# Squares added on the vector engine before their column sum, and three weight panels transferred ahead of two caches

### Which function is being tuned?

```python
def rmsnorm(x, g):
    xf = x.astype(jnp.float32)
    y = xf * lax.rsqrt(jnp.mean(xf * xf, axis=-1, keepdims=True) + EPS)
    return (y * g.astype(jnp.float32)).astype(x.dtype)
...
# memory keys: (mem @ w_xkv) by heads of 256, rmsnorm(k, p['xk_norm'])
    q = rmsnorm((hn @ p['w_xq']).reshape(B, L, X_HEADS, X_HEAD_DIM), p['xq_norm']) * (X_HEAD_DIM ** -0.5)
...
    mix, ... = parallel_mixer(rmsnorm(x, p['norm_mix']), pos, past_kv, s0_re, s0_im, p)
    h = x + mix
    h = h + cross_attention(rmsnorm(h, p['norm_x']), mkv, p)
    f, new_conv = conv_ffn(rmsnorm(h, p['norm_ffn']), conv_buf, p)
    return h + f, ...
```

### Which lines change?

The squares of h (8 tiles, twice: after O and after XO) are added up tile by tile on VectorE into the first of them, and TensorE takes one column sum of the result; the two tiles of squares of each head's cross query and of each head's memory key are added in the same way, and one column sum is left for each head. SyncE issues the first three w_xq panels ahead of the cached memory, its mask and the convolution state; the waits for the outputs of keys and values move up with them.

```diff
         sp.wait_ge(a_tr, G)
         sp.dma_start(hT[:], I["x_rows"]).then_inc(h_ld, 16)
         weights(MORE_SLOTS_FROM - 1, MORE_SLOTS_FROM)
+        sp.wait_ge(k_st, 16 * 5)
+        sp.wait_ge(v_st, 16 * 3)
         sp.wait_ge(a_x, 6)
         sp.wait_ge(m_x, 2)
+        weights(MORE_SLOTS_FROM, MORE_SLOTS_FROM + MORE)
         sp.dma_start(CMK[:], I["cache_mem_k"]).then_inc(cm_ld, 16)
         sp.dma_start(CMV[:], I["cache_mem_v"]).then_inc(cm_ld, 16)
         sp.dma_start(xmask[:], I["xmask"]).then_inc(cm_ld, 16)
         sp.dma_start(cst[:], I["conv_state"]).then_inc(cst_ld, 16)
-
-        sp.wait_ge(k_st, 16 * 5)
-        sp.wait_ge(v_st, 16 * 3)
-        weights(MORE_SLOTS_FROM, len(PANELS))
+        weights(MORE_SLOTS_FROM + MORE, len(PANELS))
...
+        def add_key_squares(j):
+
+            dve.wait_ge(ev_a, ACT_TO[unit_of("MK", 2 * j + 1) + 1])
+            nc.vector.tensor_tensor(SQM[:, 2 * j], SQM[:, 2 * j], SQM[:, 2 * j + 1], ALU.add).then_inc(k2_add, 1)
+
         dve.wait_ge(a_ld, 16)
+        add_key_squares(0)
         masked(0)
         gate()
         memory_norm(0)
+        add_key_squares(1)
         copy_p(0)
         memory_norm(1)
...
+        add_key_squares(2)
         masked(1)
         memory_norm(2)
+        add_key_squares(3)
         copy_p(1)
...
                 nc.vector.tensor_scalar(XB[:, n], hT[:, n], col(gain, n), None, ALU.mult).then_inc(n_n, 1)
+                if n > 1:
+                    add_square(kind, n - 1)
+            add_square(kind, KT - 1)
+
+        def add_square(kind, n):
+
+            s = 0 if kind == "O" else 1
+            dve.wait_ge(n_sq, KT * s + n + 1)
+            if n > 1 or s:
+                dve.wait_ge(n_add, (KT - 1) * s + n - 1)
+            nc.vector.tensor_tensor(sqh[:, 0], sqh[:, 0], sqh[:, n], ALU.add).then_inc(n_add, 1)
...
+        def add_query_squares(j):
+
+            dve.wait_ge(ev_a, ACT_TO[unit_of("XQ", 2 * j + 1) + 1])
+            nc.vector.tensor_tensor(zxq[:, j % 2, 0], zxq[:, j % 2, 0], zxq[:, j % 2, 1], ALU.add).then_inc(q2_add, 1)
+
         dve.wait_ge(qxm0, 1)
+        add_query_squares(0)
         for j in range(X):
+            if j < X - 1:
+                add_query_squares(j + 1)
             r = rs[:, j % 2, 0:ROWS]
...
-            column_sums(bank[7][:, 0:NMEM], SQM[:, 2 * j:2 * j + 2], k2_st)
+            pe.wait_ge(k2_add, j + 1)
+            column_sums(bank[7][:, 0:NMEM], SQM[:, 2 * j:2 * j + 1], k2_st)
...
-        def square_sum(n, k):
-
-            pe.wait_ge(n_sq, KT * n + k + 1)
-            ins = nc.tensor.matmul(bank[7][:, 0:ROWS], ones[:], sqh[:, k], start=k == 0, stop=k == KT - 1)
-            if k == KT - 1:
-                ins.then_inc(n_st, 1)
-
-        def project(n, kind):
+        def square_sum(n):
+
+            pe.wait_ge(n_add, (KT - 1) * (n + 1))
+            nc.tensor.matmul(bank[7][:, 0:ROWS], ones[:], sqh[:, 0], start=True, stop=True).then_inc(n_st, 1)
+
+        def project(kind):
 
             for k in range(KT):
                 main(unit_of(kind, k), range(6) if kind == "O" and k < MM else range(KT))
-                if k:
-                    square_sum(n, k - 1)
...
-            column_sums(bank[6 + j % 2][:, 0:ROWS], zxq[:, j % 2], q2_st)
+            pe.wait_ge(q2_add, j + 1)
+            column_sums(bank[6 + j % 2][:, 0:ROWS], zxq[:, j % 2, 0:1], q2_st)
```

More of the change, by code:

```diff
@@ L365, in build @@
     mk_st = sem("mk_st")
-    h_ld, n_sq, n_st, n_rt, n_n = sem("h_ld"), sem("n_sq"), sem("n_st"), sem("n_rt"), sem("n_n")
+    h_ld, n_sq, n_add, n_st, n_rt, n_n = (sem(n) for n in ("h_ld", "n_sq", "n_add", "n_st", "n_rt", "n_n"))
+    k2_add, q2_add = sem("k2_add"), sem("q2_add")
     q2_st, q2_v, q2_rt, q2_n, qxm0 = (sem(n) for n in ("q2_st", "q2_v", "q2_rt", "q2_n", "qxm0"))
@@ L1850, in _ @@
         pe.wait_ge(m_x, 2)
-        def square_sum(n, k):
-            pe.wait_ge(n_sq, KT * n + k + 1)
-            ins = nc.tensor.matmul(bank[7][:, 0:ROWS], ones[:], sqh[:, k], start=k == 0, stop=k == KT - 1)
-            if k == KT - 1:
-                ins.then_inc(n_st, 1)
-        def project(n, kind):
+        def square_sum(n):
+            pe.wait_ge(n_add, (KT - 1) * (n + 1))
+            nc.tensor.matmul(bank[7][:, 0:ROWS], ones[:], sqh[:, 0], start=True, stop=True).then_inc(n_st, 1)
+        def project(kind):
             for k in range(KT):
                 main(unit_of(kind, k), range(6) if kind == "O" and k < MM else range(KT))
-                if k:
-                    square_sum(n, k - 1)
-        project(0, "O")
+        project("O")
         def query_sums(j):
@@ L1875, in _ @@
             if j == 0:
-                square_sum(0, KT - 1)
+                square_sum(0)
             main(unit_of("XQ", 2 * j + 1))
@@ L1942, in _ @@
         pe.wait_ge(xm_x, 3)
-        project(1, "XO")
+        project("XO")
         for n in range(2 * NF):
@@ L1947, in _ @@
             if n == 0:
-                square_sum(1, KT - 1)
+                square_sum(1)
         for n in range(KT):
```

### What did one profiled run look like?

How to read it: one execution, slowest core, us unless ns; L and a number is a source line. 1 busy time by engine, 2 the same in 40 slices (tenths; PEclk the granted TensorE clock), 3 DMA queues, 4 the chain that set the end, 5 groups by cost and what they waited for, 6 DMA issues and landing times.

```text
span 496.6 us, 8969 instructions; the slowest of 8 cores (491.1 to 496.6 us)
## 1 busy us (share of the span) xinstructions
PE 478.5 (96%) x3606; PEld 429.6 (87%) x3606; DVE 270.5 (54%) x820; ACT 143.3 (29%) x352; POOL 74.2 (15%) x122
## 2 busy tenths in 40 slices
PE   5979999999999899999999999899999999999998
PEld 5856699899768878788877889897899999999997
DVE  0697998980028559685357333136126777776000
ACT  2322214201223121144634272124315323232000
POOL 0561005995022100500000000000000000000000
PEclk9799999999999999999999999899999999999999
DMA  6993020020023422584943338999367999965681
GB/s 170 296 318 134 1 86 2 0 84 1 7 80 100 34 84 88 106 192 150 297 164 96 93 123 220 322 333 334 100 237 247 289 288 298 277 212 183 241 288 40
DMA packets 18121, 82.11 MB, mean 165 GB/s; under 512 B 2476, under 2 KB 7452, under 8 KB 10880
## 3 DMA queue, kind: packets, MB, share of 16 engines
q1 hardware_dynamic: 16976, 79.76, 50.2%
q0 software_dynamic: 1104, 1.78, 3.2%
HBM read 79.22 MB, written 1.72 MB: 163 GB/s over the span
## 4 chain that ended last, share of the span: by engine, by line
PE 53%; DVE 6%; DMA 4%; ACT 3%; issue 1%; POOL 1%; SPq 0%; DVEq 0%; ACTq 0%
PE pair L1514 43%; DMA W<-in_w_xq 3%; DVE rs L1007 1%; DMA TZ<-MZ 1%; PE pair L1526 1%; POOL TZ L575 1%; PE pair L1915 1%; PE pair L1603 1%; PE pair L1767 1%; PE pair L1718 1%; PE pair L1887 1%; ACT L627 1%; PE pair L1638 0%; PE pair L1854 0%; ACT Sn L852 0%
## 5 line engine op out<-in xcount | busy, mean ns | idle before, releaser
L1514 PE MATMUL pair<-XB,W 128*128 128x134 f32 x832 | 97.9, 279 | 2.1 <-DMA W<-in_w_xq 2.1
L1514 PEld LDWEIGHTS pair<-XB,W 128*128 128x128 f32 x832 | 97.3, 192 | 2.3 <-DMA W<-in_w_xq 2.3
L1514 PE MATMUL pair<-W,XW 128*128 128x256 f32 x368 | 88.9, 400 | 0.0
L1514 PEld LDWEIGHTS pair<-W,XW 128*128 128x128 f32 x368 | 85.9, 315 | 1.9 <-issue 0.4
L1514 PE MATMUL pair<-XW,W 128*128 128x134 f32 (+5 forms) x288 | 66.9, 386 | 2.7 <-DVE XW L996 2.7
L1514 PEld LDWEIGHTS pair<-XW,W 128*128 128x128 f32 x288 | 47.4, 190 | 20.4 <-issue 5.5
L1007 DVE RECIPROCAL rs<-rs 128x134 f32<-128x134 f32 (+5 forms) x18 | 31.9, 1773 | 48.4 <-ACT rs L627 48.3
L1514 PE MATMUL pair<-A,W 128*128 128x134 f32 x352 | 40.5, 277 | 0.0
L1514 PEld LDWEIGHTS pair<-A,W 128*128 128x128 f32 x352 | 40.4, 189 | 0.0
L960 ACT ACTIVATE cv<-UB,cols 128x134 f32<-128x134 f32 x44 | 21.8, 499 | 52.1 <-DVE UB L1404 43.1
L1514 PE MATMUL pair<-XA,W 128*128 128x134 f32 x256 | 31.8, 278 | 0.0
(11 more groups left out here) (343 smaller groups left out, 636.6 us busy)
## 6 DMA issues: line engine op xcount, KB each, us to landing
W<-in_w_up SPq DMA_DIRECT2D x22, 1024.0 KB, 6.2
W<-in_w_down SPq DMA_DIRECT2D x16, 704.0 KB, 5.4
W<-in_w_in SPq DMA_DIRECT2D x10, 1024.0 KB, 6.0
W<-in_w_xkv SPq DMA_DIRECT2D x8, 1024.0 KB, 13.1
XW<-in_xw SPq DMA_DIRECT2D x4, 1028.0 KB, 14.1
W<-in_w_out SPq DMA_DIRECT2D x4, 1024.0 KB, 6.4
W<-in_w_xq SPq DMA_DIRECT2D x4, 1024.0 KB, 19.6
W<-in_w_xo SPq DMA_DIRECT2D x4, 1024.0 KB, 19.0
```

The lines of the kernel that those rows point to most:

```text
L1514: ins = nc.tensor.matmul(out, *pairs[k], start=k == (6 if early else 0), stop=k == (5 if early else len(pairs) - 1))
```

### How fast was the old version?

| | |
|---|---|
| time, median of 2 runs | 500.34 us (500.04 to 500.65) |
| time of the profiled execution | 498.39 us |
| its span on the slowest core (all cores 491.1 to 496.6) | 496.6 us |
| PE busy | 478.5 us (96%) |
| VectorE (DVE) busy | 270.5 us (54%) |
| ScalarE (ACT) busy | 143.3 us (29%) |
| granted clock of TensorE, 300 to 316 us | 1.00 |
| granted clock, 316 to 320 us | 0.83 |
| granted clock, 320 to 337 us | 0.94 |
| share of the DMA engines busy, 300 to 316 us | 0.97 |
| the same, 320 to 337 us | 1.00 |
| VectorE busy in the 40 us from 400 to 440 us | 30.96 us |

### What happened to the run time?

Run time went down by 0.93%.

The change takes 0.93% off: 496.04 us (median of 11 runs) against 500.36 us (median of 10), ratio 0.9907 with a 95% interval of 0.9888 to 0.9927. In some executions of any of these kernels the cores of one die run at a lower clock and the time is longer; every ratio is formed from the other executions alone, so it is not the quotient of the two medians, and where too few of those were left there is none. The ratio times 500.36 us is a gain of 4.7 us (3.6 to 5.6), clear of the noise and under 2%. The profiled execution took 493.83 us, its slowest core 492.0 us; the eight cores have 487.7 to 492.0 us, on average 489.8 us, where before they had 491.1 to 496.6, on average 494.2 us.

The account below looks back on a forecast made before the run. The prediction took TensorE, busy for 96% of the span, as the bound. Gains of 4.3 + 1.8 + 2.1 + 1.4 = 9.6 us less 1.7 us of waits left 7.9 us: 492.3 us, range 489.4 to 496.3.

Parts of the forecast that it names:

- The sums of h: Squares of h: 14 column sums go (16 become 2) at 0.24 us each, with the additions on VectorE hidden.
- The memory keys: Column sums of the memory keys: four matmuls of 256 columns go at 0.45 us each, gaining 1.8 us.
- The cross queries: Cross queries: four column sums go at 0.24 us each; the last sum waits some 0.7 us for eviction and addition.
- The wait for the first panel and the clock behind it: Start of the cross queries: 2.1 us of waiting for w_xq goes, and 1.4 us of slow first unit.
- The fourth panel behind the caches: Cross queries: the fourth w_xq panel lands no sooner while TensorE comes 4 to 5 us sooner; 1 us allowed.
- The strongest way to the other side: Late panels, clock dips and waits on VectorE at every sum give back over 9.6 us, ending at 502 us.

### Why was the prediction right in the outcome and too high in the gain?

Forecast: 492.3 us within 489.4 to 496.3, most likely no change beyond 2%. Measured: 496.04 us, a gain of 4.7 us where 8.0 were forecast (7.9 by its terms). Direction and range held, the range with 0.3 us to spare; the gain was forecast too large by 3.3 us, because the memory keys and the first panel's wait were priced too high.

**Main cause.** The gain has two sources. First, three w_xq panels ahead of the cached memory: alone this gave a ratio of 0.9949, 2.5 us, since on every core the cross queries then begin without waiting for their first panel (2.12 us in the trace of before, on the core that sets the time). Second, 14 column sums of h fewer: 1.6 us around the output projection (16.6 to 15.0 us from it to the cross queries) and 1.6 us around the second projection (140.1 to 138.5 us from it to the end). The first 1.6 us come only together with the new order: with the sums of h alone, in the old order, the wait for the panel grew to as much as 3.8 us and from the output projection to the end of the cross queries nothing was gained. These two changes without the rest gave 0.9898 (0.9864 to 0.9931), the whole change 0.9907 (0.9888 to 0.9927). What the additions for keys and queries bring besides can't be seen in the times, and is 0.2 to 0.3 us in the traces.

**The sums of h, forecast 3.4 us (14 x 0.24): right.** 3.2 us in the traces. The price of a matmul was taken from 24 of them in 5.92 us, which is 0.25 us and partly at a lowered clock; on a core without the dip they took 5.67 us, 0.24 us each. The additions are hidden, as was said: TensorE has a unit of 1.8 us to do before it takes the one sum that is left, and that sum has no idle time before it.

**The memory keys, forecast 1.8 us: the step that failed.** The forecast took the four matmuls removed at their full price and set no wait against them. With the additions for the keys alone the kernel took 499.15 us, ratio 1.0007 (0.9987 to 1.0027), and 0.17 us was left in the trace. The first two sums gave 0.50 us of the 0.9 taken out of them. Behind the third, a chain over VectorE decides when TensorE goes on: a reciprocal of 1.75 us, two products of 0.88 us in all, and a copy. It did so in the kernel before as well, where TensorE waited 0.31 us for that copy, so the matmuls removed beside it gained nothing. The fourth addition was put into this chain, ahead of the copy: it made it 0.33 us longer, and TensorE now waits 0.90 us for the addition instead. Transposes of the attention scores, which TensorE reached sooner, waited 0.25 us for ScalarE, where the core read of before had no wait.

**The cross queries, forecast 0.96 us less a wait of 0.7: nearly.** The last sum waited 0.74 us for its addition in the whole change, and 0.97 us where only the order and the queries were changed; there 0.1 us was left of the gain (17.1 to 17.0 us).

**The wait for the first panel and the clock behind it, forecast 2.1 + 1.4 us: right in kind, too large.** Both were read on the slowest core of one execution; the order alone gave 2.5 us, and 1.9 us on the average of the eight cores. In the trace of before only that core had a slow stretch behind the wait (18.9 us for the cross queries against 17.2 on the other seven). That the time loses both terms in full only when the slowest core is also one with a dip fits these numbers, but was not tested by itself.

**The fourth panel behind the caches, allowance of 1 us: right in size, with some luck.** The kind of wait was foreseen, but its size was not worked out. It was 1.54 us on the slowest core; six cores waited 0.4 to 1.5 us, two did not, and the average cost was 0.6 us. With that panel moved ahead too, no core waited, and the ratio was 0.9884 (0.9838 to 0.9930).

The sum with measured terms: order 2.5, h 3.2, keys 0.2, queries 0.1, less some 1 us for the fourth panel (between its 0.6 us on average and 1.6 us on the slowest core): 5.0 us, against 4.7 measured (3.6 to 5.6). The strongest way to the other side, a wait at every sum and panel with a falling clock each time, came true in part: TensorE waits for the fourth addition of the keys, for the last one of the queries and for the fourth panel. The clock did not fall behind the longest of them: after the wait of 1.54 us the granted clock was 1.00, and two units took 3.94 us where the two before the wait took 3.83.

### What carries over to other kernels?

Work taken off a bound engine is worth its time only if what it used to cover is ready sooner as well: look for what the engine will reach early, and for the place in the other engine's queue where the replacement stands. A short wait in the trace of before is the sign: 0.31 us of TensorE's time showed that a chain over VectorE ended last behind the memory keys. There the matmuls removed were worth nothing, and an addition put into that chain cost 0.33 us, while fourteen additions whose result TensorE takes only after a whole unit of other work were free. Removing work just ahead of a transfer that is late moves nothing; put the transfer first, then remove the work.

### What did the hardware show?

**Transfers in flight land about in the order of issue.** The cached keys took 9.0 us to land when issued first, on the slowest core before, and 17.4 us when issued behind three panels of 1 MB, on the slowest core after. The DMA engines were 97 to 100% busy from 300 to 337 us before; after, they were 86% busy from 300 to 315 us and 100% from there to 328 us. In the same two traces the four w_xq panels went from 19.6 to 12.7 us in the median. The Trainium skill, page "DMA: Bandwidth & Descriptors", section "Queues, rings and completion order", says that the transfers issued by SyncE share one ring on each DMA engine and that its descriptors are taken in ring order. The trace agrees, with the numbers above. 1 MB takes some 3 us of the stream (an estimate from 334 GB/s from 320 to 337 us before), so what is put ahead delays a transfer by about that for each megabyte: the cached keys by 8.4 us for three panels.

**A wait costs more than its length on some cores only.** Seven cores of before, with waits of 0.4 to 1.7 us, and five of the kernel with h alone, with 0.5 to 2.3 us, showed no slower stretch behind them (the kernel with h alone is the one with the squares of h added and the old transfer order); a wait of 2.12 us on one core of before and waits of 3.4 to 3.8 us on three cores with h alone were each followed by a slower stretch, on one of them with the granted clock at 0.50, that is 1.2 GHz. The Trainium skill, page "TensorE: Matmul & The Clock Gate", section "What's actually happening", names 1.2 and 2.4 GHz as the two states of the clock and idleness as what lets it fall; the trace agrees with the level of 0.50 and with the idle stretch ahead of it. Why one core dips behind 2.1 us and another not behind 2.3 us stays open here. So does a dip without a wait: on core 4 of before the granted clock was 0.57 from 252 to 256 us, though TensorE's records fill all of the 8 us ahead (a unit of the memory keys, column sums, and small matmuls of the windowed attention).
